# One load queue in reading order, two w_ada units aside, and forget logits ahead of Q in a conditioned decoder layer

### Which function is being tuned?

```python
mod = silu(c) @ w_ada + b_ada                 # six vectors of 1024: sh1, sc1, gt1, sh2, sc2, gt2
h = rmsnorm(x, g_pre_mix) * (1.0 + sc1) + sh1
qd, kd, vd, qf, kf, vf, fl = split(h @ w_in)
# 4 differential heads: softmax(q k / 8 + T5 bias), p0 - lam * p1, times vd, rmsnorm
# 8 forgetting heads:   cum = cumsum(log_sigmoid(fl + b_f)); softmax(q k / 8 + cum_q - cum_k), times vf
y = concat(o_d, o_f) @ w_o
x = x + gt1 * rmsnorm(y, g_post_mix)
h = rmsnorm(x, g_pre_ffn) * (1.0 + sc2) + sh2
# PEER: query = h @ w_pq, top 16 of 128 keys twice, top 16 of 256 pairs, 8 heads
a = gelu(einsum(peer_u[ids], h));  y = einsum(gate * a, peer_v[ids])
x = x + gt2 * rmsnorm(y, g_post_ffn)
```

### What does the change do?

All loads go on SyncE's queue. The order is units 0 to 7, `w_q` and `w_k` of group 0, units 8 to 10, `w_q` and `w_k` of group 1, and the others between the loads of `w_v`, `w_o` and `w_pq`. Units 11 and 12 land outside the ring, in `a_aside`, on the place of `wq_diff`; `w_v` of group 0 moves to the place of `wk_diff`, and that of group 1 waits for the products of unit 12. The products on VectorE stand in other places: 36 instead of 40 stand ahead of the low parts of the second half of the probabilities, none stands between the low parts of the second QW, and 8 instead of 5 stand behind the differential heads' output. The weights of the forget logits are made in two halves, and the forget logits' matmuls stand ahead of those of Q.

```diff
--- before.py
+++ after.py
@@ -43,6 +43,7 @@
 BIAS_LOW_ROW = 64
 BIAS_ROWS = BIAS_LOW_ROW + 33
 A_SLOTS, UV_SLOTS = 3, 11
+ASIDE = [11, 12]
 ADA_UNITS = 24
 ADA1 = 8
 KB = 1024
@@ -66,6 +67,11 @@
     def after(self, ins):
         self.count(ins)
         self.wait()
+
+
+def ring_index(a):
+
+    return a - sum(a > b for b in ASIDE)
 
 
 def own_token(core, block, row):
@@ -185,7 +191,8 @@
 
         (silu_spread, square, table_sb, relb_rows, rstd_diag_x, lam_row, lam_prod, relb, relb_hl, table_r,
          xt_hi, xt_lo, wq_diff, wk_diff, wq_fox, wk_fox, qw_hi, qw_lo,
-         gt_diff, gt_fox, o_raw, o_sq, o_rstd, o_t, wv_diff, wv_fox, pt_fox_hi, pt_fox_lo, pt_diff_hi, pt_diff_lo,
+         gt_diff, gt_fox, o_raw, o_sq, o_rstd, o_t, wv_fox, wv_diff, pt_fox_hi, pt_fox_lo, pt_diff_hi, pt_diff_lo,
+         a_aside,
          wo_sb, w_pq0,
          y_sq, y_gain, h2_pre, h2, shift_spread, query, left, cand, cand_left, match, gate1, uv_rows) = region(
             "main", 128 * KB,
@@ -200,9 +207,10 @@
             [(0, "gt_diff", [P, KD, TT, N_DIFF, BLK], F32), (8 * KB, "gt_fox", [P, KD, TT, FOX_HEADS, BLK], F32),
              (24 * KB, "o_raw", [P, N_DIFF, OWN], F32), (25 * KB, "o_sq", [P, N_DIFF * OWN], F32), (26 * KB, "o_rstd", [P, N_DIFF * OWN], F32),
              (27 * KB, "o_t", [P, UNITS, OWN], F32),
-             (32 * KB, "wv_diff", [P, KD, HALF], F32), (48 * KB, "wv_fox", [P, KD, HALF], F32),
+             (32 * KB, "wv_fox", [P, KD, HALF], F32), (48 * KB, "wv_diff", [P, KD, HALF], F32),
              (64 * KB, "pt_fox_hi", [P, TT, T], F32R), (72 * KB, "pt_fox_lo", [P, TT, T], F32R),
              (88 * KB, "pt_diff_hi", [P, TT, T // 2], F32R), (92 * KB, "pt_diff_lo", [P, TT, T // 2], F32R)],
+            [(32 * KB, "a_aside", [P, 2, 2 * D], F32)],
             [(80 * KB, "wo_sb", [P, UNITS, D], F32), (112 * KB, "w_pq0", [P, KD, 4, P], F32)],
             [(0, "y_sq", [P, KD, OWN], F32), (2 * KB, "y_gain", [P, HALF], F32), (4 * KB, "h2_pre", [P, KD, OWN], F32),
              (6 * KB, "h2", [P, KD, 2, OWN], F32), (10 * KB, "shift_spread", [P, KD, OWN], F32), (12 * KB, "query", [P, 2, 4 * OWN], F32),
@@ -234,7 +242,7 @@
         bias_loaded, forget_loaded, places_loaded = (sem(n) for n in ("bias_loaded", "forget_loaded", "places_loaded"))
         x_loaded = [sem(f"x_loaded{i}") for i in range(TT)]
         a_loaded = [sem(f"a_loaded{i}") for i in range(A_SLOTS)]
-        a2_loaded = [sem(f"a2_loaded{i}") for i in range(A_SLOTS)]
+        aside_loaded = [sem(f"aside_loaded{i}") for i in range(len(ASIDE))]
         wq_loaded = [[sem(f"wq_loaded{g}{i}") for i in range(2)] for g in range(2)]
         wk_loaded = [[sem(f"wk_loaded{g}{i}") for i in range(2)] for g in range(2)]
         wv_loaded = [sem(f"wv_loaded{g}") for g in range(2)]
@@ -279,6 +287,12 @@
         wq_of, wk_of = [wq_diff, wq_fox], [wk_diff, wk_fox]
         row_width = [OWN, P]
 
+        def ada_place(a):
+            return a_aside[:, ASIDE.index(a), :] if a in ASIDE else a_raw[:, ring_index(a) % A_SLOTS, :]
+
+        def ada_loaded(a):
+            return aside_loaded[ASIDE.index(a)] if a in ASIDE else a_loaded[ring_index(a) % A_SLOTS]
+
         def qw_bank(i):
             return 2 + i % 4
 
@@ -297,9 +311,10 @@
 
             def load_ada(a):
 
-                if a >= A_SLOTS:
-                    sp.wait_ge(ada_step, 2 * (a - A_SLOTS + 1))
-                sp.dma_start(a_raw[:, a % A_SLOTS, :], w_ada[a]).then_inc(a_loaded[a % A_SLOTS], 16)
+                if a not in ASIDE and ring_index(a) >= A_SLOTS:
+                    before = next(b for b in range(a) if b not in ASIDE and ring_index(b) == ring_index(a) - A_SLOTS)
+                    sp.wait_ge(ada_step, 2 * (before + 1))
+                sp.dma_start(ada_place(a), w_ada[a]).then_inc(ada_loaded(a), 16)
 
             def load_q(g):
                 for i in range(2):
@@ -310,30 +325,38 @@
                     cols = slice(i * HALF, (i + 1) * HALF)
                     sp.dma_start(wk_of[g][:, :, cols], w_k[g, :, :, cols]).then_inc(wk_loaded[g][i], 16)
 
-            for a in range(ADA1 - 2):
+            def load_o(i):
+                sp.dma_start(wo_sb[:, 2 * i:2 * i + 2, :], w_o[:, 2 * i:2 * i + 2, :]).then_inc(wo_loaded[i], 16)
+
+            for a in range(ADA1):
                 load_ada(a)
             load_q(0)
-            for a in range(ADA1 - 2, ADA1):
+            load_k(0)
+            for a in range(8, 11):
                 load_ada(a)
-            load_k(0)
             load_q(1)
             load_k(1)
-
             sp.wait_ge(qw_mm, KD)
+            for a in range(11, 14):
+                load_ada(a)
             sp.dma_start(wv_diff[:, :, :], w_v[0]).then_inc(wv_loaded[0], 16)
+            for a in range(14, 16):
+                load_ada(a)
+            sp.wait_ge(ada_step, 2 * (max(ASIDE) + 1))
             sp.dma_start(wv_fox[:, :, :], w_v[1]).then_inc(wv_loaded[1], 16)
-
-            def load_o(i):
-                sp.dma_start(wo_sb[:, 2 * i:2 * i + 2, :], w_o[:, 2 * i:2 * i + 2, :]).then_inc(wo_loaded[i], 16)
-
             sp.wait_ge(qw_mm, 2 * KD)
             load_o(0)
+            for a in range(16, 19):
+                load_ada(a)
             sp.wait_ge(scores_mm, PASSES)
             load_o(2)
             load_o(3)
             sp.dma_start(w_pq0[:, :, :, :], w_pq[0]).then_inc(pq_loaded[0], 16)
+            load_ada(19)
             sp.wait_ge(g_mm, KD // 2)
             load_o(1)
+            for a in range(20, ADA_UNITS):
+                load_ada(a)
             sp.wait_ge(turned, PASSES)
             sp.dma_start(keys_sb[:, :, :], keys).then_inc(keys_loaded, 16)
             sp.wait_ge(g_mm, KD // 2 + KD)
@@ -382,15 +405,6 @@
             nc.gpsimd.memset(q_t[:, :, :], 0.0).then_inc(consts_ready, 1)
             nc.gpsimd.memset(cum_rows[:, :], 1.0).then_inc(consts_ready, 1)
 
-            def load_later_ada(a):
-
-                pool.wait_ge(ada_step, 2 * (a - A_SLOTS + 1))
-                pool.dma_start(a_raw[:, a % A_SLOTS, :], w_ada[a]).then_inc(a2_loaded[a % A_SLOTS], 16)
-
-            pool.wait_ge(wq_loaded[1][1], 16)
-            for a in range(ADA1, ADA_UNITS):
-                load_later_ada(a)
-
             pool.wait_ge(y_mm, 1)
 
             def gather(n):
@@ -455,11 +469,11 @@
                 keys_high(2 * k)
                 keys_high(2 * k + 1)
                 first_mods(k)
-            for k in range(4, KD - 1):
-                first_mods(k)
+            first_mods(4)
             act.wait_ge(bias_mm, 1)
             act.activation(bias_hi[:, :], ps[:, 6, :], ACT.Copy).then_inc(bias_hi_done, 1)
-            first_mods(KD - 1)
+            for k in range(5, KD):
+                first_mods(k)
 
             def query_rows_out(g):
                 act.wait_ge(q_rows_mm, g + 1)
@@ -656,12 +670,10 @@
 
                 n = ada_n[0]
                 a = n // 2
-                slot = a % A_SLOTS
                 at = n % 2 * KD + a if a < ADA1 else n
                 if n % 2 == 0:
-                    loaded, first = (a_loaded, slot) if a < ADA1 else (a2_loaded, ADA1 + (slot - ADA1) % A_SLOTS)
-                    dve.wait_ge(loaded[slot], 16 * ((a - first) // A_SLOTS + 1))
-                tile = a_raw[:, slot, (n % 2) * D:(n % 2 + 1) * D]
+                    dve.wait_ge(ada_loaded(a), 16 if a in ASIDE else 16 * (ring_index(a) // A_SLOTS + 1))
+                tile = ada_place(a)[:, (n % 2) * D:(n % 2 + 1) * D]
                 V.tensor_tensor_reduce(tile, tile, silu_row[:, :], 1.0, 0.0, ALU.mult, ALU.add,
                                        mod_sum[:, at // KD, at % KD:at % KD + 1]).then_inc(ada_step, 1)
                 ada_n[0] += 1
@@ -675,21 +687,29 @@
                 V.tensor_tensor(xt_lo[:, k, :], ps[:, 2 + k % 4, :], xt_hi[:, k, :].bitcast(F32), ALU.subtract).then_inc(xt_lo_done, 1)
 
             dve.wait_ge(silu_row_ready, 1)
-            for k in range(KD):
+            def forget_weights(half):
+
+                part = slice(4 * half, 4 * half + 4)
+                dve.wait_ge(mod1_ready, 8 * half + 8)
+                steps.after(V.tensor_tensor(wfl_gained[:, part, :], wfl_sb[:, part, :], mod[:, 1, part].unsqueeze(2).to_broadcast([P, 4, FOX_HEADS]), ALU.mult))
+                dve.wait_ge(wfl_clear, 1)
+                steps.after(V.tensor_copy(wfl_hi[:, part, :], wfl_gained[:, part, :]))
+                V.tensor_tensor(wfl_lo[:, part, :], wfl_gained[:, part, :], wfl_hi[:, part, :].bitcast(F32), ALU.subtract).then_inc(wfl_ready, 1)
+
+            for k in range(4):
                 ada_tiles(2)
-                if k < 4:
-                    xt_low(2 * k)
-                    xt_low(2 * k + 1)
+                xt_low(2 * k)
+                xt_low(2 * k + 1)
+            ada_tiles(2)
+            forget_weights(0)
+            ada_tiles(2)
+            dve.wait_ge(bias_hi_done, 1)
+            V.tensor_tensor(bias_lo[:, :], ps[:, 6, :], bias_hi[:, :].bitcast(F32), ALU.subtract).then_inc(bias_lo_done, 1)
```

(46 more changed lines are left out.)

### What does the profiler show before the change?

The page is one execution under the profiler, slowest core; times in us unless marked ns, Lnnn a source line. Parts: engine busy times, 40 slices in busy tenths (PEclk is TensorE's granted clock), DMA queues, the critical chain, the costliest instruction groups (busy, mean ns, idle before and its releaser), DMA issues.

```text
span 438.1 us, 4118 instructions; the slowest of 8 cores (430.7 to 438.1 us)
## 1 busy us (share of the span) xinstructions
PE 287.9 (66%) x1520; PEld 186.8 (43%) x1520; DVE 232.6 (53%) x546; ACT 93.3 (21%) x198; POOL 78.5 (18%) x112
## 2 busy tenths in 40 slices
PE   3493399977999049999789948444544426344743
PEld 1481067876799049983587617111111101011110
DVE  2395518748665260151473369459543794444443
ACT  4452237335214000432222011011000110000002
POOL 5300001000001000000036122333332224233000
PEclk9996799998799655999995569768786668668778
DMA  7979999987179993009719999999999999999991
GB/s 191 359 253 309 290 329 313 344 284 236 52 278 286 316 350 126 0 1 308 268 60 303 337 333 346 336 344 341 342 331 324 336 340 345 337 343 342 340 335 46
DMA packets 18646, 121.10 MB, mean 276 GB/s; under 512 B 2147, under 2 KB 2659, under 8 KB 5570
## 3 DMA queue, kind: packets, MB, share of 16 engines
q0 software_dynamic: 11664, 84.14, 56.8%
q1 hardware_dynamic: 6368, 36.26, 25.6%
q10 hardware_dynamic: 594, 0.44, 0.3%
HBM read 120.57 MB, written 0.26 MB: 276 GB/s over the span
## 4 chain that ended last, share of the span: by engine, by line
DMA 50%; PE 22%; DVE 16%; issue 4%; SPq 3%; POOL 2%; ACT 2%; POOLq 0%; DVEq 0%
DMA uv_rows<-in_peer_uv,ids 33%; DMA a_raw<-in_w_ada 11%; DVE a_raw L665 5%; DMA wq_fox<-in_w_q 4%; PE ps L1094 3%; DVE uv_rows L943 3%; PE ps L1264 3%; PE ps L982 3%; PE ps L983 3%; DMA xr<-in_x_in 3%; PE ps L984 3%; POOL uv_rows L404 2%; PE ps L1178 2%; SPq L306 2%; PE ps L1117 2%
## 5 line engine op out<-in xcount | busy, mean ns | idle before, releaser
L1264 PE MATMUL ps<-uv_rows,diag 128*64 128x512 f32 x256 | 88.2, 849 | 89.1 <-DVE diag L955 89.1
L943 DVE CUSTOM_DVE_ANT_0 uv_rows<-uv_rows,ps 128x1024 f32<-128x1024 f32 x64 | 77.4, 1220 | 81.4 <-DMA uv_rows<-in_peer_uv,ids 81.3
L404 POOL DMA_INDIRECT uv_rows<-in_peer_uv,ids x64 | 60.9, 951 | 184.5 <-PE ps L1264 110.6
L1264 PEld LDWEIGHTS ps<-uv_rows,diag 128*64 128x64 f32 x256 | 23.5, 194 | 151.5 <-DVE diag L955 104.5
L665 DVE CUSTOM_DVE_ANT_0 a_raw<-a_raw,silu_row 128x1024 f32<-128x1024 f32 x48 | 56.6, 1221 | 29.7 <-DMA a_raw<-in_w_ada 29.6
L607 ACT ACTIVATE act_sb<-dots 128x4 f32<-128x4 f32 (+2 forms) x19 | 3.9, 205 | 165.6 <-DVE dots L943 165.6
L388 POOL DMA_DIRECT2D a_raw<-in_w_ada x16 | 8.5, 534 | 140.1 <-DVE mod_sum L665 90.3
L1224 PEld LDWEIGHTS ps<-h,w_pq 128*128 128x128 f32 x192 | 28.2, 239 | 1.6 <-issue 1.6
L1224 PE MATMUL ps<-h,w_pq 128*128 128x64 f32 x192 | 28.4, 323 | 0.0
L982 PE MATMUL ps<-xt_hi,qw_hi 128*128 128x512 f32 (+3 forms) x64 | 21.8, 341 | 0.0
L983 PE MATMUL ps<-xt_lo,qw_hi 128*128 128x512 f32 (+3 forms) x64 | 21.5, 335 | 0.0
(11 more groups left out here) (250 smaller groups left out, 448.2 us busy)
## 6 DMA issues: line engine op xcount, KB each, us to landing
a_raw<-in_w_ada POOLq DMA_DIRECT2D x16, 1024.0 KB, 10.4
a_raw<-in_w_ada SPq DMA_DIRECT2D x8, 1024.0 KB, 12.4
w_pq<-in_w_pq SPq DMA_DIRECT2D x4, 2048.0 KB, 18.8
wo_sb<-in_w_o SPq DMA_DIRECT2D x4, 1024.0 KB, 9.7
xr<-in_x_in SPq DMA_DIRECT2D x4, 512.0 KB, 9.4
wq_diff<-in_w_q SPq DMA_DIRECT2D x2, 1024.0 KB, 11.0
wk_diff<-in_w_k SPq DMA_DIRECT2D x2, 1024.0 KB, 19.6
wq_fox<-in_w_q SPq DMA_DIRECT2D x2, 1024.0 KB, 21.1
```

What stands on the lines that cost most here:

```text
L404: pool.indirect_dma_start(uv_rows[:, n % UV_SLOTS, :], None, peer_uv, bass.IndirectOffsetOnAxis(ap=ids[:, n:n + 1], axis=0)).then_inc(uv_l ...
L943: V.tensor_tensor_reduce(uv_rows[:, slot, 0:D], uv_rows[:, slot, 0:D], ps[:, 5:7, :].rearrange("p a n -> p (a n)"), 1.0, 0.0, ALU.mult, AL ...
L1264: done = mm(ps[half * OWN:(half + 1) * OWN, 0, :], diag[:, g % DIAGS, e, :], uv_rows[:, slot, D + half * HALF:D + (half + 1) * HALF], star ...
```

### How fast was the old version?

| | |
|---|---|
| time, median of 3 runs | 441.02 us (440.15 to 442.33) |
| profiled execution, slowest core (core 5) | span 438.1 us, cores 430.7 to 438.1 us |
| busy: TensorE / VectorE / ScalarE / GpSimd | 287.9 / 232.6 / 93.3 / 78.5 us |
| moved by DMA | 121.10 MB, mean 276 GB/s over the span |
| issue of the first gather of expert rows | 225.10 us |
| chain that ended last, by engine | DMA 50%, TensorE 22%, VectorE 16% |
| its two largest lines | loads of uv_rows 33%, loads of a_raw 11% |

### What happened to the run time?

Faster: a run takes 7.4% less time than it did.

The time fell from 440.58 to 408.31 us (median of four executions each; ratio 0.9264, 95% interval 0.9233 to 0.9295): 32.3 us less, 0.3 us from the forecast of 408. Executions in which one die ran at a lower clock than the other are left out throughout; of the kernel with 40 products ahead this leaves two, and of the one with products among the low parts a single one, while its trace is read on cores 4 to 7, the die that ran at the usual clock.

What follows compares the result with a forecast made beforehand. The prediction took a chain of TensorE stages, held by late w_ada units, to bound the kernel before the gathers. Gains 4.5 + 6 + 3 + 16 + 6.5 = 36 us, less 3 us, gave 33 us, so 408 us, range 397 to 421.

Steps and rivals of the forecast that it cites:

- held by late w_ada units: Before the gathers, late w_ada units hold the TensorE chain three times, as a waiting product holds everything behind it on VectorE.
- the end moves as the first gather does: From the first gather (225.1 us) on, DMA runs at 325 to 345 GB/s; the change leaves that part alone.
- Third step: TensorE's 16.2 us wait for the probabilities goes, with 18 units ahead of them landed by about 120 us: 16 us.
- The half clock behind it: The 64 products behind the probabilities, 13.55 us at clock 0.50, take about 7 at full clock: 6 to 7 us gained.
- First step: Q's 14.1 us wait for h_own shrinks: units 6 and 7 precede w_q, forget logits run while w_q lands; 4 to 5 us.
- Second step: Low parts of the second QW no longer follow a unit taking 26.45 us; idle time and clock from 94 to 106: 6 us.
- 3 us more in the scores behind it: Scores behind the second QW's low parts gain some 3 us if they no longer start at half clock.
- A charge of 3 us for new waits on the one queue: On the in-order queue, w_v for the forgetting heads waits behind 13 units and w_o behind unit 19: 3 us lost.
- The forecast's way to a slower kernel: Queue waits for VectorE with w_v or w_o stuck; TensorE waits 15 us twice at half clock: 443 us; slower, chance 0.03.

### Why was the prediction right, with one step and one charge too large?

The main cause of the measured outcome is the place of four products on VectorE. A unit is a 1 MB load of `w_ada`, VectorE makes two products of each, and a product that waits for its unit holds all that stands behind it: here the low parts of the probabilities, without which TensorE cannot go on. Before, 40 products stood ahead of the low parts of the forgetting heads' probabilities; 36 were done at 137.4 us, about 5 us before TensorE could use the low parts, and the last four waited 10.0 and 5.5 us for units 18 and 19. Moved alone in the kernel before, with all loads as they were, these four products took the time from 442.1 to 418.13 us (ratio 0.9461, 0.9422 to 0.9499). Put back alone in the kernel after, they took it to 433.7 and 435.6 us, beside 442.1 us of the kernel before. That is 24 to 25 of the 32 us.

Two smaller parts were put back alone as well. `w_q` between units 5 and 6 made the kernel 5 to 8 us slower (413.1 to 415.9 us against 408.3 us), and four products among the low parts of the second QW (Q of the forgetting heads times `w_k`) 4 us, in one execution. What the two units outside the ring give was not run by itself.

Point by point:

- **That the kernel before was held by late w_ada units in front of an in-order VectorE, and that the end moves as the first gather does.** Right. VectorE waited 29.6 us for units before and 4.2 us after, on the slowest core of each; the first gather moved by 33.8 us on the mean of the cores, and from there to the end it is 213.0 and 213.7 us.
- **Third step of the forecast, TensorE's wait for the probabilities, 16 us.** Right: 16.2 us before, 0.8 us after. The eight cores of before show 15.2 to 16.4 us each, so the row of one core stood for all; on their mean the step gained 15.1 us.
- **The half clock behind it, 6 to 7 us.** Right: the 64 products with `w_v` take 7.09 us at granted clock 1.00 where they took 13.55 us at 0.50 after the idle stretch, and the mean of the cores gains 7.0 us over them. The Trainium skill, page "TensorE: Matmul & The Clock Gate", section "Part 1: The HAM clock gate", has TensorE at 1.2 GHz after idleness and at 2.4 GHz when busy. The trace agrees on the first half, 0.50 behind 16.2 us of idle time and 1.00 where the wait is 0.8 us. On the second half it differs, and the measurement decides: with TensorE busy 14.93 of 15 us the clock stayed 0.50.
- **First step, units 6 and 7 ahead of w_q, 4 to 5 us.** Right in size: the first QW (Q times `w_k` of the differential heads) begins 4.6 us earlier. Of the two reasons that were given only one shows. With `w_q` put back between units 5 and 6 alone, unit 7 needed 7.0 us more to land and the first QW began at 64.7 us (after: 58.5, before: 63.1), so with this order undone the rest of the change costs 1.6 us there; by which of its pieces is not shown. That the forget logits run while `w_q` lands brought nothing that can be measured in the total: with Q ahead of them again the kernel took 407.9 us, and the first QW began 1.0 us later. Half of the logits need unit 7 as well, and start 0.43 us apart there against 0.23 us behind Q.
- **Second step, the late unit ahead of the second QW's low parts, 6 us.** This is the step that missed: its term was mis-sized, and its reason holds for two cores of eight. The forecast took one load of 26.45 us, called it unit 8 (it was the third that GpSimd issued, unit 10), and took its effect from core 5. VectorE's waits for a unit from 85 to 110 us in the kernel before:

```profile
core 2 of [0, 1, 2, 3, 4, 5, 6, 7], span 437.9 us
...
DVE a_raw L665 <- DMA a_raw<-in_w_ada: 4.0, 1, 4.0
...
core 5 of [0, 1, 2, 3, 4, 5, 6, 7], span 438.1 us
...
DVE a_raw L665 <- DMA a_raw<-in_w_ada: 5.2, 1, 5.2
```

  On the other six cores it is 1.4 us or nothing. From the start of the second QW to the low parts of the first probabilities these six took 11.9 or 12.0 us before, cores 2 and 5 took 14.6 and 15.7 us, and all take 8.8 us after: 6.9 us gained on core 5, 4.0 us on the mean. What every core had there was the four products of 1.14 us among the low parts: from the last product with `w_k` to the low parts of the first probabilities six cores took 4.7 or 4.8 us before and all take 1.7 us after. With these four products put back alone it was 4.7 or 4.8 us again, although no unit was late.
- **3 us more in the scores behind it, if they no longer start at half clock.** Right in size, 2.8 us on the mean of the cores, and for the reason given on six of them. Before, the granted clock fell to 0.50 on all eight cores at some point from 100 to 114 us; after, it did so there on cores 5 and 6 alone, and the other six stood at 1.00 from 92 to 108 us. Before (core 5) and after (core 6):

```profile
109.70:114.50 4.80, 4.80 (x13) 3.74 (x12) 3.93 (x4) 2.14 (x3) 0.00 (x0) 0.50 0.25 104
```

```profile
102.00:104.00 2.00, 2.00 (x7) 1.52 (x6) 2.00 (x5) 2.00 (x3) 0.00 (x0) 0.50 0.22 94
```

- **A charge of 3 us for new waits on the one queue.** Too large. The way from the first QW to the second grew from 28.3 us on every core to 29.5 us on the mean, 1.2 us: four cores wait 0.2 to 0.9 us for `w_q` of the second group, and cores 2, 5 and 6 run part of the first QW at half clock. The waits that were named, for `w_v` and `w_o`, did not come, and on the slowest core of after 36 products are done 3.9 us before the high parts that they precede. No cost of the single queue as such is seen between a kernel with `w_q` between the units on one queue (413.1 to 415.9 us) and one with the old loads on two queues (414.7 us), though these two differ in the places of later units too. The Trainium skill, page "DMA: Bandwidth & Descriptors", section "Issuing engines are not separate DMA queues", says that loads started by different engines interleave on the same 16 DMA engines; the two times fit that.

On the mean of the cores the parts are 4.6 - 1.2 + 4.0 + 2.8 + 15.1 + 7.0 + 1.4 us, the last of them in the rows by probabilities of the forgetting heads, and with 0.1 us behind them they make the 33.8 us to the first gather, where 33 us were forecast. So the second step was 2.0 us and the wait 0.9 us too much, the charge 1.8 us too much, and 1.4 us were not counted; that these nearly cancel is luck, and the 0.3 us between 408.3 us and the forecast say nothing of how well each part was known. The forecast's way to a slower kernel, one queue standing with needed loads stuck in it, is real: the same queue with four more products ahead of the probabilities gave back some 25 of the 32 us. There VectorE waited 14.4 us for unit 19, and TensorE 18.5 us for VectorE, and not for `w_v` or `w_o`.

### What carries over to other kernels?

When work that needs late data is filled into an in-order engine, compare, piece by piece, the time when it can be done with the time when the next engine needs what stands behind it; here 36 pieces fitted 5 us ahead of the need and the next four cost 24 us, and moving them needed no change to a load. A load order in reading order pays where the unit is on the path (2 MB ahead of unit 7 were 7.0 us), and it holds only for the program that it was made for. Before a wait of one core is put into a sum, read it on the other cores: the wait of 16.2 us stood on all eight with 15.2 to 16.4 us, the one of 5.2 us on two.

### What did the runs show of the hardware?

The half clock outlasted the idle stretch ahead of it by far. In before the granted clock was 0.50 over the whole stretch from 159 to 174 us, although TensorE was busy in 14.93 of its 15 us, with 64 products of 64 columns each; it rose within the products of 512 to 128 columns that came next, whose 512-column starts lay 0.43 us apart at 175 us and 0.23 us apart at 177 us. So beside its own 16.2 us the idle stretch cost 6.5 us in the stage behind it.

A shorter wait can stand ahead of a half clock too, but does not settle it: before, TensorE waited 2.4 to 3.5 us for the low parts of the first probabilities and all eight cores fell to 0.50 around it; after, the wait was 0.5 us on all eight, and two cores fell to 0.50 even so. What sets those two apart stays open.

How long a 1 MB load takes went with what stood ahead of it: 10.4 us from issue to landing in the median of GpSimd's 16 units in before, 26.45 us for one of them, 20.6 us for unit 19 behind unit 18 and 4 MB of other loads, in the kernel after with four more products ahead. For the last one the bytes account for all of it: between the landings of unit 18 (133.44 us) and unit 19 (150.20 us) lie 5 MB, 5.24 million bytes in 16.8 us or 313 GB/s, about what the page shows for busy slices.
